# Layer 2's last ten memory units multiplied in fp32, diagonals built early, in a two-layer decoder step

**Trace summary.** One profiled execution on the slowest core, in us unless ns is written; L12 is line 12 of the kernel. 1 busy time (PEld: TensorE's weight loads), 2 busy tenths in 40 slices (PEclk: granted clock), 3 DMA queues, 4 the chain that ended last, 5 costly groups with the idle time before them and its releaser, 6 DMA issues.

```text
span 917.6 us, 13540 instructions; the slowest of 8 cores (907.2 to 917.6 us)
## 1 busy us (share of the span) xinstructions
PE 853.1 (93%) x5654; PEld 795.1 (87%) x5654; DVE 384.4 (42%) x777; ACT 272.6 (30%) x588; POOL 167.1 (18%) x106
## 2 busy tenths in 40 slices
PE   3899899999998999998999999998878989999996
PEld 3779788879996889888999999998777969899996
DVE  1949960001136753325143432029994243344401
ACT  4816312130042442224134432012124322344400
POOL 3436803032012221022001102004315000000000
PEclk9999999999999898998999999999999998999999
DMA  8823422024073429871567878755455694688860
GB/s 264 300 82 114 116 91 69 24 69 145 1 224 113 136 68 286 302 215 48 184 185 256 261 236 241 240 169 171 151 168 172 194 347 140 209 298 285 295 234 24
DMA packets 44013, 163.54 MB, mean 178 GB/s; under 512 B 5136, under 2 KB 6192, under 8 KB 42160
## 3 DMA queue, kind: packets, MB, share of 16 engines
q1 hardware_dynamic: 38496, 136.87, 47.0%
q0 software_dynamic: 4016, 18.37, 6.5%
q10 hardware_dynamic: 1440, 7.43, 2.5%
HBM read 156.43 MB, written 6.22 MB: 177 GB/s over the span
## 4 chain that ended last, share of the span: by engine, by line
PE 78%; DVE 9%; DMA 7%; ACT 2%; issue 2%; POOL 1%; ACTq 0%; SPq 0%; DVEq 0%; POOLq 0%
PE ps L657 32%; PE ps L621 13%; PE ps L995 10%; DVE cacc L1450 6%; PE ps L699 5%; PE ps L583 4%; DMA pgk<-in_ck,pt 4%; PE ps L597 4%; DMA prm<-in_par 2%; PE ps L882 1%; DMA raw_wh<-in_wts 1%; PE ps L934 1%; PE ps L966 1%; PE ps L745 1%; PE ps L872 1%
## 5 line engine op out<-in xcount | busy, mean ns | idle before, releaser
L657 PE MATMUL ps<-Hn,raw_wl 128*128 128x164 f32 (+1 forms) x880 | 120.5, 297 | 7.7 <-DVE uc L1450 4.9
L657 PEld LDWEIGHTS ps<-Hn,raw_wl 128*128 128x128 f32 x880 | 117.4, 192 | 9.8 <-issue 8.9
L657 PE MATMUL ps<-Hn,raw 128*128 128x164 f32 (+1 forms) x848 | 113.4, 293 | 2.8 <-DVE uc L1450 2.6
L657 PEld LDWEIGHTS ps<-Hn,raw 128*128 128x128 f32 x848 | 110.8, 190 | 3.5 <-issue 3.4
L1450 DVE SCALAR_TENSOR_TENSOR frow<-U,prm,frow 128x164 f32<-128x164 f32 (+1 forms) x176 | 59.9, 382 | 110.1 <-ACT frow L1056 110.1
L440 POOL TENSOR_TENSOR wl<-raw,wh 128x1024 fp32r<-128x1024 f32 x32 | 80.4, 2522 | 126.1 <-ACT wh L1056 125.9
L621 PE MATMUL ps<-wh,xh 128*128 128x512 f32 x176 | 70.3, 399 | 1.2 <-ACT mv L1056 1.2
L621 PE MATMUL ps<-wh,xl 128*128 128x512 f32 x176 | 69.6, 395 | 0.0
L621 PE MATMUL ps<-wl,xh 128*128 128x512 f32 x176 | 69.2, 393 | 0.0
L1447 DVE TENSOR_TENSOR X<-ps,X 128x164 f32<-128x164 f32 (+1 forms) x40 | 12.6, 316 | 130.5 <-PE ps L995 79.5
L1450 DVE SCALAR_TENSOR_TENSOR cacc<-uc,prm,cacc 128x130 f32<-128x130 f32 x184 | 63.1, 421 | 1.1 <-ACT cacc L1056 0.9
(11 more groups left out here) (271 smaller groups left out, 1396.9 us busy)
## 6 DMA issues: line engine op xcount, KB each, us to landing
raw<-in_wts SPq DMA_DIRECT2D x140, 512.0 KB, 4.7
raw_wl<-in_wts SPq DMA_DIRECT2D x92, 512.0 KB, 4.7
raw_wh<-in_wts SPq DMA_DIRECT2D x28, 512.0 KB, 4.7
xk<-in_xk ACTq DMA_DIRECT2D x4, 1026.0 KB, 24.1
out_mk<-mkT POOLq DMA_DIRECT2D x2, 1024.0 KB, 8.4
out_mv<-mv POOLq DMA_DIRECT2D x2, 1024.0 KB, 11.2
cmk<-in_cmk POOLq DMA_DIRECT2D x2, 1024.0 KB, 7.1
cmv<-in_cmv POOLq DMA_DIRECT2D x2, 1024.0 KB, 9.6
```

Of the source, the lines that this page charges most:

```text
L657: ins = mm(ps[:, bank(t), 0:n], w[:, k * P:(k + 1) * P], rhs(k), start=k == 0, stop=k == KC - 1)
```

**Old kernel.**

| | value |
|---|---|
| time, median of 3 runs | 924.07 us (921.47 to 940.09) |
| the profiled execution: its time, span | 919.38 us, 917.6 us |
| spans of the eight cores | 907.2 to 917.6 us |
| busy: TensorE, VectorE, ScalarE, GpSimd | 853.1 (93%), 384.4 (42%), 272.6 (30%), 167.1 us (18%) |
| busy in 500 to 560 us (first ConvFFN): TensorE, VectorE, GpSimd | 60.00, 23.59, 2.35 us |
| busy in 640 to 660 us (conv module): TensorE, VectorE, GpSimd | 16.41, 19.83, 7.70 us |
| one low half of a unit on GpSimd, one diagonal block (median) | 2.36, 1.50 us |
| granted TensorE clock, 640 to 660, 660 to 690 us | 1.00, 0.92 of full |

**Reference program.**

```python
def conformer_conv(h, buf, w1, b1, dw, dwb, ln_g, ln_b, w2, b2):
    a, gt = jnp.split(h @ w1 + b1, 2, axis=-1)
    u = a * jax.nn.sigmoid(gt)
    full = jnp.concatenate([buf.astype(u.dtype), u], axis=1)
    c = layernorm(causal_dwconv(full, dw) + dwb, ln_g, ln_b)   # 31 taps per channel
    return jax.nn.silu(c) @ w2 + b2, full[:, -(CONV_W - 1):]
...
for l in range(DEPTH):
    ...
    mk = (mem_prompt @ xa_wk[l]).reshape(bp, N_MEM, H_X, HD_X)
    mv = (mem_prompt @ xa_wv[l]).reshape(bp, N_MEM, H_X, HD_X)
    xp = xp + cross_attn(rmsnorm(xp, g_cross[l]), mk, mv, xa_wq[l], xa_wo[l])
    ...
```

**Modification.** Units 6 to 15 of layer 2's memory are no longer split: a second copy of the memory is loaded as fp32 (`memr3`, over the first ConvFFN's U), and `direct_unit` multiplies it with the raw weights. Three units instead of five stand between the conv's chunks (after chunks 2, 4 and 6), and three instead of one right behind the last diagonals. All eight diagonal blocks are built on GpSimd in the first ConvFFN, into a ring of 8, and neither ScalarE nor GpSimd splits anything in the conv module. Slots 8 to 11 join the ring from w1's unit 4 instead of from wq1's unit 4.

```diff
-DIAG_RING = 4
+DIAG_RING = KC
...
-CONV_MEM = (2, 3, 4, 5, 6)
+CONV_MEM = (2, 4, 6)
+
+DIRECT = 6
...
-         (UNIT["wq1", 4], (8, 9, 10, 11, 4, 5, 6, 7, 0, 1, 2, 3)))
+         (UNIT["w1", 4], (8, 9, 10, 11, 4, 5, 6, 7, 0, 1, 2, 3)))
...
+        memr3 = place("memr3", [P, KC, MEM], at=where["U"])
...
-            for c in range(6):
+            for c in range(DIRECT):
                 lo("mem1", c)
-            ffn_out(0)
-            load(stf[:, :, :], a["stf"][1], "ld_stf")
...
-            for c in range(DIAG_RING):
+            for c in range(KC):
                 diagonals(c)
+            ffn_out(0)
+            load(memr3[:, :, :], a["mem"], "ld_mem2")
+            load(stf[:, :, :], a["stf"][1], "ld_stf")
             done(pool, "dn0", KC - 1)
             load(us[:, :, :], a["stc"], "ld_us")
-            for c in range(DIAG_RING, KC):
-                lo("mem1", c + 2)
-                diagonals(c)
-            lo("mem1", 10)
-            lo("mem1", 11)
...
-            for c in range(12, 16):
-                lo("mem1", c)
...
+            def direct_unit(c):
+                landed(pe, "mem1", c)
+                w = raw_of("mem1", c)
+                if c == DIRECT:
+                    pe.wait_ge(ss("ld_mem2"), 16)
+                if c < KC:
+                    pe.wait_ge(ss("mk_ev"), KC + c - 1)
+                    for k in range(KC):
+                        ins = mm(ps[:, bank_of_memory(1, c), 0:MEM], w[:, k * P:(k + 1) * P], memr3[:, k, :],
+                                 start=k == 0, stop=k == KC - 1)
+                else:
...
+                    for k2 in range(2):
+                        for m in range(MT):
+                            ins = mm(ps[:, 6 + m, :], memr3[:, 2 * kk + k2, m * P:(m + 1) * P],
+                                     w[:, k2 * 512:(k2 + 1) * 512], start=kk == 0 and k2 == 0,
+                                     stop=kk == 3 and k2 == 1)
+                ins.then_inc(ss("mem_used"), 1)
...
                 if c in CONV_MEM:
-                    fill(6 + CONV_MEM.index(c), 1)
+                    fill(DIRECT + CONV_MEM.index(c), 1)
             diagonal_taps(KC - 1)
-            fill(11, 1)
+            fill(9, 3)
...
-                if c in (0, 1):
-                    hi("mem1", 6 + c)
-                elif c >= 3:
-                    if c in (3, 4):
-                        memory_out(1, 3 + c)
-                    hi("mem1", 5 + c)
+                if c - 1 in CONV_MEM and CONV_MEM.index(c - 1) < 2:
+                    memory_out(1, DIRECT + CONV_MEM.index(c - 1))
```

More of the change, by code:

```diff
@@ L120 @@
                 STREAM.append(("mem1", 6 + CONV_MEM.index(_c)))
-        STREAM += [("mem1", _c) for _c in range(11, 16)]
+        STREAM += [("mem1", _c) for _c in range(DIRECT + len(CONV_MEM), 16)]
         STREAM += [("w2", _c) for _c in range(KC)]
@@ L141, with is_direct @@
 IS_SPLIT = ("mem0", "mem1", "rk", "rv", "sv", "sk")
+def is_direct(name, c):
+    return name == "mem1" and c >= DIRECT
 SPLIT_NO = {}
 for _u in STREAM:
-    if _u[0] in IS_SPLIT:
+    if _u[0] in IS_SPLIT and not is_direct(*_u):
         SPLIT_NO[_u] = len(SPLIT_NO)
@@ L308, in build @@
         memr2 = place("memr2", [P, KC, MEM], at=where["G"])
+        memr3 = place("memr3", [P, KC, MEM], at=where["U"])
+        assert where["memr3."] <= where["U."]
         region("V")
@@ L323, in build @@
         diag = place("diag", [P, DIAG_RING, PE_TAPS, P], at=where["V"])
-        assert where["diag."] <= where["pb."]
+        assert where["diag."] <= where["pT"]
         region("G")
@@ L403, in slot_free @@
             def slot_free(name, c):
-                if name in IS_SPLIT:
+                if is_direct(name, c):
+                    sp.wait_ge(ss("mem_used"), c - DIRECT + 1)
+                elif name in IS_SPLIT:
                     sp.wait_ge(ss("w_lo"), SPLIT_NO[name, c] + 1)
@@ L423, in _ @@
                 elif SLOT[n] == 8:
-                    sp.wait_ge(ss("split_used"), SPLIT_NO["mem1", 2 * KC - 1] + 1)
+                    sp.wait_ge(ss("split_used"), SPLIT_NO["mem1", DIRECT - 1] + 1)
                 sp.dma_start(raw_slot(n), a["wts"][n]).then_inc(ss(f"w_in{SLOT[n]}"), 16)
@@ L516, in ffn_out @@
                 pool.dma_start(o["ffn"][l], fo[:, :, :]).then_inc(ss("stored_f"), 16)
-            for c in range(6):
+            for c in range(DIRECT):
                 lo("mem1", c)
-            ffn_out(0)
-            load(stf[:, :, :], a["stf"][1], "ld_stf")
             taps = prm[:, PCOL["cf"]:PCOL["cf"] + KC * CFP].rearrange("p (c t) -> p c t", t=CFP)
             def diagonals(c):
-                if c >= DIAG_RING:
-                    pool.wait_ge(ss("c_pe"), c - DIAG_RING + 1)
                 pool.tensor_tensor(
@@ L563, in _ @@
             mm = pe.matmul
+            def direct_unit(c):
[9 more added lines that the diff above has]
+                else:
+                    half, kk = (c - KC) // 4, (c - KC) % 4
+                    if kk == 0 and half == 0:
+                        pe.wait_ge(ss("mk_ev"), 2 * KC)
+                    elif kk == 0:
+                        pe.wait_ge(ss("mv_ev"), 3)
+                    for k2 in range(2):
[4 more added lines that the diff above has]
+                ins.then_inc(ss("mem_used"), 1)
             def memory_unit(l, c, act):
@@ L893, in fill @@
                 for c in range(c0, c0 + n):
-                    memory_unit(1, c, (mh2, ml2))
+                    if is_direct("mem1", c):
+                        direct_unit(c)
+                    else:
+                        memory_unit(1, c, (mh2, ml2))
             pe.wait_ge(ss("y_ev"), 1)
@@ L1101, in memory_out @@
             def memory_out(l, c):
-                act.wait_ge(ss("split_used"), SPLIT_NO[f"mem{l}", c] + 1)
+                if is_direct(f"mem{l}", c):
+                    act.wait_ge(ss("mem_used"), c - DIRECT + 1)
+                else:
+                    act.wait_ge(ss("split_used"), SPLIT_NO[f"mem{l}", c] + 1)
                 if c < KC:
@@ L1417, in _ @@
             memory_out(1, 11)
-            hi("mem1", 13)
             for i in range(2):
@@ L1421, in _ @@
                 fn(sqn[:, 4 * i:4 * i + 4, 0:W1], cvo[:, 4 * i:4 * i + 4, :], ACT.Square, ss("l_sq"), scale=D ** -0.5)
-            hi("mem1", 14)
             act.wait_ge(ss("l_sum"), 2)
@@ L1425, in _ @@
             table("silu_and_others")
-            hi("mem1", 15)
             for c in range(KC):
@@ L1766, in ffn @@
                     dve.wait_ge(ss("stored_c"), 32)
+                    dve.wait_ge(ss("mem_used"), 2 * KC - DIRECT)
                 ready(copy(U[:, :, 0:2], stf[:, :, :]))
```

**Effect.** The edit saved 1.3% of the run time.

The changed kernel takes 911.97 us (median of five runs, 909.50 to 939.80) against 924.07 us: 0.9867 of the time before, with a 95% interval of 0.9838 to 0.9895. It is faster by 12.1 us, less than 2%. The profiled execution took 909.50 us (919.38 before), its slowest core's span is 907.7 us, and TensorE is busy for 94% of it. Times are compared only where TensorE's granted clock was alike: all four experiments ran on a first chip where it was low for every kernel (0.87 of full in 560 to 600 us in their four traces; the kernel before took 969.49 us there), three ran again on a second chip (the kernel before 922.46 us), and runs in which some cores show a lower clock than the others, among them two of the five above and three of the four with GpSimd made busy on the second chip, stay out of the ratios.

The account below looks back on a forecast made before the run. The prediction took VectorE's taps, stretched by GpSimd, to bound the conv module, with TensorE filling gaps. Its terms summed as -15.7 + 4.1 = -11.6 us, so 912 us, range 904 to 921 us.

Parts of the forecast that it names:

- VectorE sets the pace, and GpSimd stretches it: Conv module: eighteen taps take 4.65 us with GpSimd quiet, 8.01 beside its work; seven undisturbed cycles need 50.9 us, 15.7 less.
- I expect VectorE to stay the limit: Conv module: TensorE has about 7.6 us of work per chunk, close to VectorE's 7.27 us cycle, with slack at the start.
- An fp32 unit takes an estimated 3.5 us, a split one 2.82: Direct units on TensorE: 0.85 ns per column, so 8 instructions of 512 columns need 3.5 us; hidden in the conv.
- The stretch from the last gate to the second weight matrix gives back 3.4 us: Behind the conv's last gate: three units follow the last diagonals, about 26.3 us against 22.9 before, 3.4 us lost.
- The terms that were listed: Last gate to second weight matrix: 1.3 + 10.5 us, mean sum 1.8, two units 7.0, variance sum 1.8, one unit 3.5.
- The last unit: The last memory unit, now direct in fp32, was to give back 0.7 us more.
- The larger ring gains nothing: the next products ran without a gap: Larger ring of slots: no gain claimed, since the next products already ran without a gap.

**Why the prediction was right, and where it missed.**

The main cause, shown from both sides: GpSimd at rest lets VectorE's taps run undisturbed in the conv module, which shortens the time between the first and the last gate from 66.62 to 50.44 us. In both kernels VectorE waits only 0.9 us in that time, for ScalarE, so the difference lies in the length of its own instructions. With GpSimd work that nobody uses put back into the changed kernel the time between the gates was 65.5 us again, and its one comparable run took 932.45 us, 1.011 of the kernel before. With GpSimd at rest but every memory unit still multiplied in the split form (its low half left out, the high half taken twice), the kernel before fell to 908.31 us, 0.9839 of itself. All taps of the conv module, before and after (ns shortest, median, longest):

```profile
L1450 DVE SCALAR_TENSOR_TENSOR cacc<-uc,prm,cacc x184: 341/349/2517, 621.7 to 695.0; 128x130 f32<-128x130 f32 x184
L1476 DVE SCALAR_TENSOR_TENSOR cacc<-uc,prm,cacc x184: 342/348/358, 618.4 to 676.6; 128x130 f32<-128x130 f32 x184
```

The Trainium skill, "SBUF — State Buffer", section "Who interferes with whom", says that a VectorE instruction with two SBUF inputs contends with a GpSimd instruction that reads SBUF, and that the order of issue decides who blocks. The traces agree on the first: a tap reads two SBUF tiles, its median is 0.349 us, and beside GpSimd's 2.36 us subtractions one tap took up to 2.517 us; in the changed kernel the longest is 0.358. What decides who blocks no run here shows, and a GpSimd instruction that only writes was not tried.

Point by point:

- "VectorE sets the pace, and GpSimd stretches it": right. Seven gate cycles were forecast at 50.9 us together, a gain of 15.7; they took 50.44, a gain of 16.2.
- "I expect VectorE to stay the limit": half right. VectorE waited for no TensorE product between the first and the last gate, so it still sets the last gate. But TensorE idles only 0.4 us there, behind the last gate, and the chain of waits now runs through it alone. The forecast's own figures came close to saying so: about 7.6 us of TensorE work per chunk against a cycle of 7.27 us. With two more units moved between the chunks VectorE waited 5.6 us for TensorE between the gates, and the kernel took 0.9924 of the time before instead of 0.9867. The two engines limit the stretch together.
- "An fp32 unit takes an estimated 3.5 us, a split one 2.82": right; 3.43 to 3.45 us. The Trainium skill, "FP8 and Floating Point Precision", section "TensorE Precision Notes", says that true fp32 takes four passes through the array; the traces agree in proportion, 3.43 us for four products against 2.8 us for twelve of the same width in the split form, 3.7 times the time per product.
- "The stretch from the last gate to the second weight matrix gives back 3.4 us": right; 26.49 against 22.93 us, 3.6 back. The terms that were listed add up to 25.9 us, though, and not to the 26.3 that was used; they leave out the 0.7 us from the last gate to the last diagonals. The last unit cost 0.6 us more (0.7 forecast), and the second weight matrix took 15.12 us instead of 15.72, which was not forecast: ScalarE's last copy of a high half, 1.06 us on the chain ahead of its SiLU wherever units 14 and 15 are split, is gone, and with it TensorE's wait of 0.5 us for the first SiLU.
- "The larger ring gains nothing: the next products ran without a gap": the gain is indeed none, but a gap opened. The last memory unit, 15, is multiplied behind the second weight matrix, and SyncE, which fills slots in order, stood still for that product in both kernels. Before, it did so for 11.5 us, at the first of the four slots that join the ring, with four units of the next weight matrix already sent. Now unit 15's own raw slot stays taken until then (it used to be free as soon as the unit was split), and SyncE stands still for 20.0 us, with only three sent. Its waits before, in 700 to 750, and after, in 690 to 740 (total us, times, longest), and the busy time after (span; busy us of TensorE, its weight loads, VectorE, ScalarE and GpSimd with their counts; granted clock, DMA share, GB/s):

```profile
SPq L425 <- PE ps L597: 11.5, 1, 11.5
SPq L437 <- PE ps L587: 24.9, 2, 20.0
```

```profile
704.00:714.00 10.00, 10.00 (x69) 8.11 (x68) 3.83 (x11) 1.60 (x5) 0.00 (x0) 1.00 0.01 2
714.00:724.00 10.00, 8.36 (x72) 8.04 (x71) 0.43 (x2) 3.43 (x6) 0.54 (x1) 1.00 0.63 188
724.00:734.00 10.00, 7.47 (x60) 6.69 (x58) 0.00 (x0) 1.12 (x4) 0.00 (x0) 1.00 1.00 298
```

  In the ten microseconds before 714 the DMA engines moved next to nothing (share 0.01; 0.31 in the kernel before in the ten until its unit 15 was done), then they ran full while TensorE lost time. TensorE waited for weights for 0.7 to 3.8 us on the eight cores there, 1.7 on average, against 0 to 1.2 and 0.2 before. No run changed that slot alone, so this cause is read from the traces: with GpSimd at rest, split units and the ring of before, SyncE stood still for 11.5 us and TensorE waited 0.7 us on average; with five direct units between the chunks it was 20.0 and 2.2 us. This term was left out of the sum.

The sum that was measured: 12.6 us less from the first product with w1 to the second weight matrix (94.15 to 81.52), 0.6 less in that matrix, 0.6 more in the last unit and about 1.5 more for weights, together 11.1 us. The forecast was 11.6; the profiled executions differ by 9.9 us and the medians by 12.1, between 9.7 and 15.0 by the interval. That the total was met so closely is in part luck: the two terms that were missed, 0.6 and 1.5 us, are small and have opposite signs.

**What to carry to other kernels.**

When VectorE is the chain and GpSimd works beside it, price GpSimd's work at VectorE's expense: compare one VectorE train with GpSimd quiet and one beside it, in the same trace, and the VectorE instructions behind it too. Work for GpSimd that can be done elsewhere in time belongs where VectorE has slack, as the eight diagonal blocks here, and paying 0.6 us of TensorE time per unit to be rid of the rest is a bargain while TensorE idles. Once the first engine is freed, look how much slack the next one has, and ask what each buffer that is now held longer keeps from being filled.

**What was not expected.**

- GpSimd can lose as well, but VectorE never gets away free. With the low halves alone in the conv module, two subtractions took 2.4 us while the taps beside them stretched by 2.1 us per train. Two others took 5.45 and 5.73 us while the taps kept their 4.65, and then held up VectorE's next short instruction, 1.97 us instead of 0.20. All four began 1.5 to 1.9 us into their trains; what decides between the two is not shown.
- In the first ConvFFN the eight diagonal blocks went along with a rise of VectorE's busy time from 23.59 to 31.13 us in 60 us, and no cost shows, since TensorE was busy for all 60.
- More filler between the chunks made the kernel slower, not equal (0.9924 of the time before instead of 0.9867): 2.4 us more in the stretch, because the wait behind the last gate then had too little to fill it.
